# Sums of squares for five norms: every tile's square added by TensorE between output blocks, none by GpSimd

## What was changed

GpSimd's additions and their buffer go. TensorE multiplies every tile's square with the ones matrix and accumulates in PSUM bank 2: behind block i (from 1 on) comes the product for tile i-1, behind the last block also that for the last tile. ScalarE reuses a buffer of squares once its product is done, and waits for all eight products before the logarithm. GpSimd's piece loop is now a hardware loop in these projections too.

```diff
             def square(i):
                 act.wait_ge(c.bank_free.sem, c.bank_free.at(3 + i))
                 if i >= 4:
-                    act.wait_ge(squares_added.sem, squares_added.at(max(i - 4, 1)))
+                    act.wait_ge(c.summed.sem, c.summed.at(i - 3))
                 act.activation(sq[:, i % 4, :], dst[:, i, :], ACT.Square).then_inc(c.squared.sem, 1)
...
                 square(nb - 1)
-                act.wait_ge(c.summed.sem, c.summed.at(1))
+                act.wait_ge(c.summed.sem, c.summed.at(nb))
...
-            def add_square(i):
-                pool.wait_ge(c.squared.sem, c.squared.at(i + 1))
-                if i >= 2:
-                    pool.wait_ge(squares_added.sem, squares_added.at(i - 1))
-                pool.tensor_tensor(square_sum, sq[:, 0, :] if i == 1 else square_sum, sq[:, i % 4, :], ALU.add
-                                   ).then_inc(squares_added.sem, 1)
-
             def one(i, r, q, m, s):
                 pool.wait_ge(c.hi_done.sem, c.hi_done.at(1) + m)
                 pool.tensor_tensor(half(c.w_lo, s), raw(s), half(c.w_hi, s).bitcast(F32), ALU.subtract
                                    ).then_inc(c.lo_done.sem, 1)
-                if weight and q == np_ - 1 and i >= 4:
-                    add_square(i - 3)
-            pieces(one, None if weight else pool.Fori, halved)
-            if weight:
-                add_square(nb - 3)
-                add_square(nb - 2)
+            pieces(one, pool.Fori, halved)
...
+            def total_of(i):
+                pe.wait_ge(c.squared.sem, c.squared.at(i + 1))
+                pe.matmul(rs, c.ones, sq[:, i % 4, :], start=i == 0, stop=i == nb - 1).then_inc(c.summed.sem, 1)
+
+            def with_total(i, r, q, m, s):
+                one(i, r, q, m, s)
+                if q == np_ - 1 and i:
+                    total_of(i - 1)
             if src:
                 one(0, 0, 0, 0, 0, first=True)
-            pieces(one, None if weight else pe.Fori, 1 if src else 0)
             if weight:
-                pe.wait_ge(squares_added.sem, squares_added.at(nb - 2))
-                pe.matmul(rs, c.ones, square_sum, start=True, stop=False)
-                pe.wait_ge(c.squared.sem, c.squared.at(nb))
-                pe.matmul(rs, c.ones, sq[:, (nb - 1) % 4, :], start=False, stop=True).then_inc(c.summed.sem, 1)
+                pieces(with_total, None, 1 if src else 0)
+                total_of(nb - 1)
+            else:
+                pieces(one, pe.Fori, 1 if src else 0)
```

More of the change, by code:

```diff
@@ L419, in linear_block @@
         whole = c.sb(ctx, "whole", [P, 4, T])
[L420 to L423, removed]
+        normal_made, normal_high, normal_low = (
+            Tally(c.nc, ctx, "normal_made"), Tally(c.nc, ctx, "normal_high"), Tally(c.nc, ctx, "normal_low"))
         rs = c.ps[:, 2, :]
@@ L618, in linear_block @@
         c.squared.close(nb)
-        c.summed.close(1)
+        c.summed.close(nb)
         c.log_done.close(1)
```

## The computation

```python
def rms_norm(x, w):
    xf = x.astype(jnp.float32)
    y = xf * lax.rsqrt(jnp.mean(xf * xf, axis=-1, keepdims=True) + NORM_EPS)
    return (y * w.astype(jnp.float32)).astype(x.dtype)

def swiglu(h, w_gate, w_up, w_down):
    return (jax.nn.silu(h @ w_gate) * (h @ w_up)) @ w_down

# per layer: x = x + projection(...);  h = rms_norm(x, w)
```

## The kernel as it stood

| | |
|---|---|
| median of three runs | 4296.14 us |
| profiled execution, its own time | 4295.83 us |
| profiled execution, span | 4294.0 us |
| TensorE matmul busy | 3776.7 us (88%) |
| VectorE busy | 2104.6 us (49%) |
| ScalarE busy | 1543.5 us (36%) |
| GpSimd busy | 1664.8 us (39%) |
| GpSimd additions of squares | 30 of 1.28 us (median) |
| TensorE products with the ones matrix behind a block (L578 and L580) | 5 and 5, two records each |

### One profiled run, no edit

The page is one execution under the profiler, slowest core; times in us unless marked ns, Lnnn a source line. Parts: engine busy times, 40 slices in busy tenths (PEclk is TensorE's granted clock), DMA queues, the critical chain, the costliest instruction groups (busy, mean ns, idle before and its releaser), DMA issues. The chain is left out here.

```text
span 4294.0 us, 52744 instructions
## 1 busy us (share of the span) xinstructions
PE 3776.7 (88%) x17395; PEld 3085.6 (72%) x17395; DVE 2104.6 (49%) x3975; ACT 1543.5 (36%) x2470; POOL 1664.8 (39%) x907
## 2 busy tenths in 40 slices
PE   6698956999899899988769786978999889999998
PEld 5535845787667687777657664767998888988886
DVE  2643164331156232014851133134889999188786
ACT  2322244222256322223541113223334887333334
POOL 3202433443420543443534312434577666542221
PEclk8857978999899999999889998989999999999999
DMA  2101201222210222222012211222486899799997
GB/s 91 36 1 64 93 7 50 98 95 86 94 42 11 84 98 87 84 83 70 1 40 93 88 35 54 88 69 94 140 269 211 309 331 345 273 361 353 345 342 242
DMA packets 272209, 575.19 MB, mean 134 GB/s; under 512 B 119456, under 2 KB 152608, under 8 KB 271024
## 3 DMA queue, kind: packets, MB, share of 16 engines
q1 hardware_dynamic: 235200, 439.15, 30.3%
q0 software_dynamic: 36864, 134.23, 9.2%
HBM read 518.77 MB, written 54.53 MB: 134 GB/s over the span
## 5 line engine op out<-in xcount | busy, mean ns | idle before, releaser
L391 PE MATMUL ps<-h_hi,w_hi 128*128 128x512 f32 x1880 | 746.5, 397 | 140.9 <-DVEq L584 44.9
L531 POOL TENSOR_TENSOR w_lo<-ring,w_hi 128x1024 fp32r<-128x1024 f32 (+1 forms) x172 | 437.6, 2544 | 859.9 <-ACT w_hi L490 859.9
L392 PE MATMUL ps<-h_lo,w_hi 128*128 128x512 f32 x1880 | 740.1, 394 | 0.0
L393 PE MATMUL ps<-h_hi,w_lo 128*128 128x512 f32 x1880 | 739.7, 393 | 0.0
L391 PEld LDWEIGHTS ps<-h_hi,w_hi 128*128 128x128 f32 x1880 | 358.5, 191 | 226.7 <-issue 48.7
L490 ACT CAST w_hi<-ring 128x1024 fp32r<-128x1024 f32 (+1 forms) x172 | 190.5, 1107 | 781.4 <-PE ps L393 754.5
L2512 ACT CAST w_hi<-ring 128x1024 fp32r<-128x1024 f32 x270 | 282.1, 1045 | 380.6 <-PE ps L393 299.1
L2637 POOL TENSOR_TENSOR w_lo<-ring,w_hi 128x1024 fp32r<-128x1024 f32 x142 | 357.5, 2522 | 145.8 <-ACT w_hi L2512 144.5
L2685 PE MATMUL ps<-h_hi,w_hi 128*128 128x384 f32 (+1 forms) x1152 | 400.6, 348 | 15.3 <-PEq L452 14.0
L392 PEld LDWEIGHTS ps<-h_lo,w_hi 128*128 128x128 f32 x1880 | 358.7, 191 | 76.5 <-issue 1.9
L393 PEld LDWEIGHTS ps<-h_hi,w_lo 128*128 128x128 f32 x1880 | 358.2, 191 | 75.8
(11 more groups left out here) (398 smaller groups left out, 7500.4 us busy)
## 6 DMA issues: line engine op xcount, KB each, us to landing
ring<-in_expert_u SPq DMA_DIRECT2D x128, 512.0 KB, 4.8
ring<-in_expert_v SPq DMA_DIRECT2D x128, 512.0 KB, 5.8
ring<-in_w_gate_up SPq DMA_DIRECT2D x88, 512.0 KB, 3.7
acts<-expert_gelu SPq DMA_DIRECT2D x128, 192.0 KB, 3.9
gates<-peer_region SPq DMA_DIRECT2D x48, 512.0 KB, 6.7
peer_region<-acts SPq DMA_DIRECT2D x128, 192.0 KB, 4.7
peer_region<-gates SPq DMA_DIRECT2D x128, 192.0 KB, 5.7
ring<-in_w_down SPq DMA_DIRECT2D x32, 704.0 KB, 4.0
```

Of the source, the lines that this page charges most:

```text
L391: pe.matmul(out, w_hi, x_hi, start=start, stop=False)
L392: pe.matmul(out, w_hi, x_lo, start=False, stop=False)
L393: return pe.matmul(out, w_lo, x_hi, start=False, stop=stop)
L531: pool.tensor_tensor(half(c.w_lo, s), raw(s), half(c.w_hi, s).bitcast(F32), ALU.subtract).then_inc(c.lo_done.sem, 1)
```

## On the chip

Change in run time: +1.6%.

| | before | after |
|---|---|---|
| median | 4296.14 us | 4364.95 us (five runs, 4363.35 to 4366.51) |
| ratio | | 1.016, 95% interval 1.0145 to 1.0175 |
| profiled execution, its own time | 4295.83 us | 4364.95 us |
| span | 4294.0 us | 4363.2 us |
| TensorE matmul busy | 3776.7 us | 3827.9 us |

The kernel is 69 us slower, where 51 were forecast; the forecast of 4347 us, and the top of its range at 4358, are both too low. TensorE's busy time grew by 51 us and its idle time by 18.

A forecast was written before the change was run, and what follows sets the result against it. The prediction took TensorE to bound the kernel in the five projections, busy 40.00 of 40.00 us. Its sum was 4296 + 26 (products) + 25 (pauses) = 4347 us, range 4332 to 4358.

The forecast's parts named there:

- The direction: Whole kernel: slower by over 0.2%, chance 0.95; within 0.2% 0.03, faster by over 0.2% 0.02.
- 30 products with the ones matrix: Five projections, TensorE's stream: six new products per norm, 30 in all, adding 30 x 0.86 = 26 us.
- 12 pauses for a square in the down projections: Two down projections: TensorE stalls 2.1 us for six blocks of each, 12 x 2.1 = 25 us.
- That the removed GpSimd additions give nothing back: Five projections: GpSimd's 30 additions lie off the path, gain nothing; the counter-case returned up to 30 x 1.28 = 38 us.
- The price of a product: Behind a norm's last block: the old product's 1.02 us less 0.16 us gives 0.86 us of TensorE each.
- Which squares come too late: Squares come without wait in three one-piece projections; in two down projections they come late for six blocks of each.
- The length of a pause: Down projections: TensorE would go on about 0.2 us before 1085.29, square ends 1087.20, so it stalls 2.1 us.
- no reason for a lower clock behind so short a pause: Behind the down projections' pauses: the clock was expected not to fall, so no time was added.

## Looking back

### Why the prediction was too low

The direction and the main mechanism were right, the size was not: 69 us measured against 51 forecast. TensorE bounds these five projections, and the change holds it up in its own stream: by 26.5 us of added float32 products, by 27.6 us of pauses in which it waits for squares, and by 14.0 us of lower clock behind pauses. The ledger of the changed kernel, from its profile:

| term | forecast | measured |
|---|---|---|
| 30 products with the ones matrix | 30 x 0.86 = 26 us | 18 x 0.90 + 12 x 0.86 = 26.5 us |
| 12 pauses for a square in the down projections | 12 x 2.1 = 25 us | 12 x 2.30 = 27.6 us |
| lower clock behind the pauses | none | 9 x 1.56 = 14.0 us |
| stretch ahead of the first square, in three projections | none | 1.0 us |
| sum | 51 us | 69.1 us of 69.2 |

The 0.90 us are the growth of a block in the projections with one piece of weights per block (6.34 us against 5.44). In the down projections a block whose pause was followed by full clock took 18.56 us against 15.40; less a pause of 2.30 us, that leaves 0.86 us for the product.

- **That the removed GpSimd additions give nothing back: right.** They did not hold TensorE up before: in the first projection the squares of two successive blocks lie 5.43 to 5.45 us apart, ahead of GpSimd's first addition (at 720.61 us) as well as while it adds. The ledger closes within 0.1 us with nothing given back.
- **The price of a product: right.** It was read off the one float32 product of the kernel before that already stood behind a block without a wait. With all products kept, but those of the down projections taken one block later so that no pause arises, the kernel took 4319.5 us, 24 us more than before (28 products cost time there). The forecast put seven products of a norm between blocks; it is six, and the seventh stands right behind the last block. The count of six new ones, 30 in all, is right all the same.
- **Which squares come too late: right.** In the three projections with one piece per block TensorE waits for none of the squares between blocks; in the two down projections it waits for the six that ScalarE's program puts behind a cast that itself waits for the end of the same block. The order of two programs told this, before any run.
- **The length of a pause: 0.2 us short.** Forecast 2.1 us; with the waits put alone into the kernel before, a block took 17.70 us against 15.40, so 2.30 us. Over twelve pauses that is 2 us. There the first matmul behind a pause starts 2.20 us later than it would have, and the one behind it follows after 0.34 us in place of 0.23; the forecast had no such slow restart.
- **The step that failed: "no reason for a lower clock behind so short a pause".** The forecast gave this term nothing, and it alone is worth 14 us. Behind 9 of 12 pauses of 2.04 us of idleness, in a stream that was dense otherwise, TensorE's steps went from 0.23 to 0.43 us for a while and the granted clock of the stretch fell to 0.80 to 0.84. With nine spare matmuls in each pause, so that the stream is held up as long but TensorE is not idle, the clock was 1.00 in the first down projection, every block of both took 18.57 us, and the kernel took 4352.0 us, 13 us less than 4365.0. With the square taken ahead of the cast, which cuts the idle time from 2.04 to 0.77 us, no block of either down projection shows a low clock in the profile, and the kernel took 4333.0 us. The range of the forecast was closed at the top without this term.

The trace of the kernel before already holds such a fall. Between a stretch at full clock, busy for 10.94 of 12.50 us, and the first matmul of the latent attention's output projection TensorE stands idle for 2.18 us, about as long as the pauses forecast, and 0.9 us behind the restart the clock falls to its lower level:

```profile
1391.01 0.47 PE L391 MATMUL ps<-h_hi,w_hi 128*128 128x512 f32 x1 [2.18 <-DVEq L584]
...
1392.12 0.63 PE L392 MATMUL ps<-h_lo,w_hi 128*128 128x512 f32 x1
```

```profile
core 0: us, PE busy (x) PEld busy (x) DVE busy (x) ACT busy (x) POOL busy (x), PEclk, DMA share, GB/s
1376.00:1388.50 12.50, 10.94 (x76) 8.74 (x75) 7.29 (x30) 7.06 (x20) 0.00 (x0) 1.00 0.00 1
1391.90:1395.30 3.40, 3.40 (x10) 2.62 (x9) 0.00 (x0) 0.06 (x1) 0.00 (x0) 0.50 0.84 308
```

Three idle times of 1.84 to 1.87 us in the same trace (from 2268.11, 2357.27 and 2770.44 us) have no low clock behind them. So these rows give no price, but they were a reason not to put the term at nothing.

The Trainium skill, page "TensorE: Matmul & The Clock Gate", section "What's actually happening", says that "the default state is throttled, and activity releases the throttle"; the filled and the unfilled pause agree, 4352.0 against 4365.0 us. Its section "HAM oscillation — how this bites in real kernels" describes loops whose every round pays for a new fall of the clock; the trace agrees in kind, with 9 of 12 rounds here. But the section ties the fall to idle gaps longer than these. Here 2.04 us were enough, and the measurement decides.

Length alone does not decide it. With the waits alone in the kernel before, TensorE was also idle for 2.04 us twelve times, and only 4 of these pauses were followed by the low clock. The traces tell the two kinds apart. The clock changes level only at instants of one regular raster, which the program does not shift: falls of the changed kernel at 1101.51, 1121.99 and 1142.47 us are 20.48 us apart, and so are those at 1828.55, 1849.03 and 1869.51, while the pauses ahead of them end 20.14 to 20.18 us apart. So the fall follows no fixed time behind a pause. It comes 0.14 to 1.45 us behind the restart, and where it comes early the product itself is stretched (1.13 us where the fall came 1.45 us behind the restart):

```profile
1101.18 1.79 PE L562 MATMUL ps<-sq,basic 128*128 128x512 f32 x2 [2.04 <-ACT sq L471]
1121.35 1.48 PE L562 MATMUL ps<-sq,basic 128*128 128x512 f32 x2 [2.04 <-ACT sq L471]
...
1828.41 1.97 PE L562 MATMUL ps<-sq,basic 128*128 128x512 f32 x2 [2.04 <-ACT sq L471]
```

All 13 pauses of the two kernels that the low clock followed lay between two instants of the raster (two of them reach over one by 0.08 us or less); an instant fell well inside each of the 11 others. In the changed kernel a slow block of 20.1 us brings the next pause to nearly the same place in the raster, so low stretches repeat. The twelve pauses of 0.77 us all lay between two instants as well, so it was not their place that kept the clock up. This is read from the traces; no run moved a pause on purpose, and it stays open whether the place alone decides.

The last 1.0 us of the ledger goes with the clock too. From table load to first square the first down projection took 34.09 us before and 32.76 after, the latent attention's output 8.68 and 9.90, the second down 34.36 and 35.44; the granted clock there was 0.95 and 1.00, 0.80 and 0.68, 0.95 and 0.91. The idle times of 2.2 to 3.0 us ahead of these projections have the same length within 0.03 us in both kernels, but they fall elsewhere in the raster.

### What to carry to other kernels

Before moving a small sum onto the engine that bounds a stage, price the added work at that engine's pace, and compare the two programs: where the consumer asks for a result that the producer makes only once the consumer has reached that very point, every round has a pause. A pause of TensorE costs more than its length when the clock falls behind it; here 27.6 us of pauses brought 14 us of low clock, and a later place in the stream (one block on) removed both, 4319.5 us against 4365.0. Before putting a cost that a change may bring at nothing, look in the trace at hand for the same event: an idle time of 2.18 us with a low clock behind it stood there.

### What the runs showed of the hardware

- A pause of 2.04 us in a dense stream of matmuls was enough for a stretch at the lower clock, at a cost of 1.56 us; twelve of 0.77 us showed none in the profiled run. The fall came 0.14 to 1.45 us after TensorE had begun again, not in the pause itself, so a reader who looks only at the first matmuls behind a pause can miss it.
- Pauses of the same 2.04 us were followed by the low clock 9 times of 12 in one kernel and 4 times of 12 in another. The falls keep to a regular raster of instants (20.48 us from one to the next where blocks took 20.1 us), and a pause with such an instant well inside it was never followed by one, in 11 cases.
- More work can be faster: 108 spare matmuls in 12 pauses made the kernel 13 us faster than idling did.
